# mLSTM recurrence: the reciprocal root of each chunk's sums on GpSimd (one pow) or on ScalarE (Ln and Exp)

### Which function is being tuned?

```python
def step(carry, inp):
    C, n, m = carry
    ...
    num = jnp.einsum('bhls,bhsd->bhld', qk, vb) + w_inter[..., None] * jnp.einsum('bhvd,bhld->bhlv', C, qb)
    den = jnp.sum(qk, axis=-1) + w_inter * jnp.einsum('bhd,bhld->bhl', n, qb)
    h = num / jnp.maximum(jnp.abs(den), jnp.exp(-m_row))[..., None]
    ...
# behind the scan
m_hf = m_hf * lax.rsqrt(jnp.mean(m_hf * m_hf, axis=-1, keepdims=True) + EPS)
mlstm_o = jax.nn.sigmoid(mo) * (merge_heads(m_hf) * g_mlstm_head[l])
```

### What was edited?

Ln and Exp of each chunk are replaced by one tensor_tensor on GpSimd, RR to the power of a tile NH that holds -0.5. It stands in GpSimd's program behind the products of its chunk, and waits for the sum of that chunk (s_tt). One memset fills NH, and the counts of s_cinit go from 8 to 9.

```diff
+                NH = sbt(ph, "NHm", 4, F32)
...
                 def pool_m():
                     pool.memset(CT[:], 0.0).then_inc(s_cinit, 1)
+                    pool.memset(NH[:], -0.5).then_inc(s_cinit, 1)
...
                                 pool_cd(c + 1)
                             if c + 2 < c0 + 8:
                                 pool_wk(c + 2)
+                            pool_r(c)
                             if half == 1 and c - c0 < 4:
...
                 def act_r(c):
-                    act.wait_ge(s_tt, c + 1)
-                    act.activation(RR[:, c * 4:(c + 1) * 4], RR[:, c * 4:(c + 1) * 4], AF.Ln).then_inc(s_rr, 1)
-                    act.wait_ge(s_rr, 2 * c + 1)
-                    act.activation(RR[:, c * 4:(c + 1) * 4], RR[:, c * 4:(c + 1) * 4], AF.Exp, scale=-0.5).then_inc(s_rr, 1)
+                    pass
+
+                def pool_r(c):
+                    pool.wait_ge(s_tt, c + 1)
+                    pool.tensor_tensor(RR[:, c * 4:(c + 1) * 4], RR[:, c * 4:(c + 1) * 4], NH[:, 0:4], ALU.pow).then_inc(s_rr, 2)
```

More of the change, by code:

```diff
@@ L822, in pool_m @@
                             pool.wait_ge(s_gca, 4)
-                            pool.wait_ge(s_cinit, 8)
+                            pool.wait_ge(s_cinit, 9)
                         else:
@@ L952, in pe_m @@
                             else:
-                                pe.wait_ge(s_cinit, 8)
+                                pe.wait_ge(s_cinit, 9)
                             for h in range(4):
@@ L1113, in dve_g_b @@
                     dve.wait_ge(s_gcp, 2)
-                    dve.wait_ge(s_cinit, 8)
+                    dve.wait_ge(s_cinit, 9)
                     dve.tensor_scalar(RWP[0][0:1, 36:100], PS[7][0:1, 128:192], 0.0, None, ALU.max).then_inc(s_gcd, 1)
```

### What did one profiled run look like?

One profiled execution on the slowest core, in us unless ns is written; L12 is line 12 of the kernel. 1 busy time (PEld: TensorE's weight loads), 2 busy tenths in 40 slices (PEclk: granted clock), 3 DMA queues, 4 the chain that ended last, 5 costly groups with the idle time before them and its releaser, 6 DMA issues.

```text
span 1022.9 us, 17602 instructions; the slowest of 8 cores (1018.0 to 1023.3 us)
## 1 busy us (share of the span) xinstructions
PE 912.2 (89%) x6070; PEld 468.7 (46%) x6070; DVE 562.5 (55%) x746; ACT 533.3 (52%) x865; POOL 296.8 (29%) x283
## 2 busy tenths in 40 slices
PE   0499999999989679876896999999999999999997
PEld 0144557777744444353443444444444444444443
DVE  6345631221147577685885677777777777222222
ACT  2276359999945455454896544545444454211111
POOL 5000012210024643480464345444444432100000
PEclk9699999999999889997997999999999999999999
DMA  9975029780015002052893354554323221232331
GB/s 186 204 158 134 2 39 137 113 144 3 2 32 135 12 2 41 1 84 83 243 253 123 52 83 74 82 83 69 47 40 42 33 40 62 79 127 102 105 124 62
DMA packets 36164, 87.85 MB, mean 86 GB/s; under 512 B 3696, under 2 KB 3984, under 8 KB 35824
## 3 DMA queue, kind: packets, MB, share of 16 engines
q0 software_dynamic: 21456, 41.59, 26.6%
q1 hardware_dynamic: 14624, 45.15, 13.5%
HBM read 111.12 MB, written 16.79 MB: 125 GB/s over the span
## 4 chain that ended last, share of the span: by engine, by line
PE 72%; ACT 6%; DVE 6%; issue 6%; DMA 4%; another core or an unknown queue 4%; POOL 1%; DVEq 0%; ACTq 0%; SPq 0%; POOLq 0%
PE ps L1389 30%; PE ps L1465 15%; PE ps L449 6%; PE ps L882 6%; PE ps L356 3%; PE ps L466 3%; PE ps L894 3%; PE ps L364 2%; DMA sb_VA<-wada 2%; DVE sb_Ym L1174 1%; ACT sb_jkC L1303 1%; ACT sb_jkC L1311 1%; PE ps L1292 1%; DMA sb_OT<-xT 1%
## 5 line engine op out<-in xcount | busy, mean ns | idle before, releaser
L1389 PE MATMUL ps<-sb_BIGA,sb_AR 128*128 128x512 bf16 x1408 | 305.8, 381 | 0.0
L1422 DVE SCALAR_TENSOR_TENSOR sb_AR<-ps,sb_smalls,sb_AR 128x1024 f32<-128x1024 f32 (+2 forms) x176 | 225.7, 1283 | 87.8 <-ACT sb_AR L1398 78.6
L1389 PEld LDWEIGHTS ps<-sb_BIGA,sb_AR 128*128 128x128 bf16 x1408 | 138.2, 98 | 167.2 <-issue 2.4
L1398 ACT ACTIVATE sb_AR<-ps,sb_smalls 128x1024 f32<-128x1024 f32 x88 | 106.0, 1205 | 158.9 <-PE ps L1389 158.9
L1465 PE MATMUL ps<-sb_wd,sb_G 128*128 128x512 bf16 x704 | 152.1, 379 | 0.0
L554 ACT ACTIVATE sb_ptf<-ps 128x512 bf16<-128x512 f32 (+1 forms) x288 | 135.1, 834 | 2.8 <-PE ps L449 1.9
L1376 POOL TENSOR_TENSOR sb_G<-sb_AR 128x2048 bf16<-128x2048 f32 x22 | 99.7, 4531 | 71.1 <-DVE sb_AR L1422 71.1
L1465 PEld LDWEIGHTS ps<-sb_wd,sb_G 128*128 128x128 bf16 x704 | 68.9, 98 | 83.1
L449 PE MATMUL ps<-sb_AR,sb_KZ 128*128 128x512 bf16 (+1 forms) x320 | 104.2, 345 | 1.3 <-ACT sb_VA L489 0.9
L466 PE MATMUL ps<-sb_VA,sb_ptf 128*128 128x65 bf16 x1088 | 79.4, 193 | 2.0 <-issue 1.6
L1501 DVE SCALAR_TENSOR_TENSOR sb_BIGA<-ps,sb_ssE,sb_BCE 128x1024 f32<-128x1024 f32 x16 | 20.5, 1283 | 109.8 <-ACT sb_ssE L1494 109.8
(11 more groups left out here) (177 smaller groups left out, 1105.6 us busy)
## 6 DMA issues: line engine op xcount, KB each, us to landing
sb_AR<-wup POOLq DMA_DIRECT2D x44, 256.0 KB, 3.9
sb_wa<-wada POOLq DMA_DIRECT2D x36, 256.0 KB, 4.9
sb_OT<-xT SPq DMA_DIRECT2D x4, 2048.0 KB, 16.6
sb_xtC<-x SPq DMA_DIRECT2D x16, 512.0 KB, 5.7
x1s<-sb_x1C SPq DMA_DIRECT2D x16, 512.0 KB, 6.7
sb_BIGA<-x1s SPq DMA_DIRECT2D x16, 512.0 KB, 4.0
out<-sb_BIGA SPq DMA_DIRECT2D x16, 512.0 KB, 2.9
sb_FW<-wfm POOLq DMA_DIRECT2D x24, 256.0 KB, 6.2
```

Of the source, the lines that this page charges most:

```text
L1389: ii = pe.matmul(PS[4 * (w % 2) + blk], W[w % 4][:, kc * 128:(kc + 1) * 128], hblk(kc, blk), start=(kc == 0), stop=(kc == 7))
L1398: act.activation(ACC[w % 3][:, hf * 1024:(hf + 1) * 1024], PSALL[:, o + hf * 1024: o + (hf + 1) * 1024], AF.Identity, bias=smalls[:, C_FCB ...
L1422: dve.scalar_tensor_tensor(ACC[w % 3][:, lo:hi], PSALL[:, o + lo - sh: o + hi - sh], smalls[:, C_FCW + ch * 3 + tap: C_FCW + ch * 3 + tap ...
```

### How fast was the old version?

| | before |
|---|---|
| time, median of 2 | 1026.78 us (1026.75 to 1026.8) |
| the profiled execution | 1026.1 us, span of its slowest core 1023.3 us |
| spans of the cores | 1018.0 to 1023.3 us |
| busy, whole span: PE, DVE, ACT, POOL | 89%, 55%, 52%, 29% |
| first recurrence (342 to 380 us): PE, DVE, ACT, POOL busy | 26.03, 32.33, 21.15, 23.55 of 38.00 us |
| second recurrence (432 to 476 us) | 27.05, 33.43, 23.77, 26.58 of 44.00 us |

### Faster or slower?

Run time went up by 0.64%.

The changed kernel takes 1033.4 us (1032.85 to 1033.96, 2 runs) against 1026.78 us: ratio 1.0064, 95% interval 1.0045 to 1.0084, so about 6.6 us slower. The profiled execution took 1032.85 us; its cores span 1024.5 to 1031.3 us.

What follows compares the result with a forecast made beforehand. The prediction took the recurrence's VectorE and GpSimd loop as the bound, 4.95 us a step. A step of 4.4 us plus the power gave +0.2 us over 15 steps: 1026.8 + 3 = 1030 us, range 1020 to 1048.

Steps and rivals of the forecast that it cites:

- ScalarE is not the limit: Recurrence: removing ScalarE's Ln and Exp wins little, as VectorE waited for the Exp in three steps only, 2.2 us in all.
- The sum of a chunk is no longer held by VW's product: Each recurrence step: the addition into RR no longer meets GpSimd's product of VW, giving back 0.92 us.
- The loop then runs through GpSimd: Each recurrence step: signal 0.1, power X, three products 3.1, 1.24 to the addition's end; 4.4 + X against 4.95 us.
- Break-even at a power of 0.5 us: Each recurrence step: 4.4 us plus the power equals the earlier 4.95 us when the power takes about 0.5 us.
- The power's price: GpSimd in the recurrence: a power on four elements a partition estimated at 0.5 to 1.0 us.
- The table load in the next stage: Stage after the recurrence: exponential tables are now loaded there, perhaps 0 to 1 us more.
- the prediction's own sum: Recurrence: a step of 4.4 us plus the power against 4.95, taken over 15 steps.
- The 3 us: Whole kernel: growth of 0.2 us a step over 15 recurrence steps, added to 1026.8 us.

Runs made afterwards that it cites:

- E2: Not a run: the tile that takes EPS * max(den^2, floor), written by two tiny VectorE operations, the square and the maximum.

### Why was the prediction right in its direction and in its loop, and wrong in its sum?

The main cause first. The change makes GpSimd wait for each chunk's sum before it starts its next three products (VW, CD and WK), and puts a power of 1.02 us in front of them. So the products come later in the step. In the first recurrence they then meet two tiny VectorE operations, the square and the maximum that write the tile E2 (EPS * max(den^2, floor)), and each of the two is held until a product ends: the step is 5.12 us instead of 4.2 to 4.5. In the four steps of the second recurrence in which GpSimd also issues two loads, the issues stand behind the power as well, and GpSimd's own work fills the step: 5.23 of 5.41 us. Shown by two runs. The kernel before with nothing but this wait and a power whose result nobody reads had the changed kernel's steps, 5.12 us in the first recurrence and 5.42 where loads are issued, and was 0.55% slower (changed kernel: 0.64%). The changed kernel without the two VectorE operations had steps of 4.16 to 4.33 us in the first recurrence, where the 0.36 us less of VectorE's own work would have given 4.76, but still 5.20 us in three of the steps with loads, where GpSimd had no gap left; as a whole it was 0.16% faster than before.

1. **ScalarE is not the limit, and little is won by taking its Ln and Exp away: right.** VectorE waited for the Exp 2.2 us before, in three chunks, and waits for the power 3.5 us after, in three chunks. Behind the last sum of the recurrence nothing hides it: from there to the next stage it is 4.5 us, before 3.9.

2. **The sum of a chunk is no longer held by VW's product: right.** It took up to 1.08 us before on core 4 (up to 1.40 on core 5) and 0.16 to 0.22 after. This was forecast to give back 0.92 us a step. In the first recurrence there was much less to give back: its sums took 0.16 to 0.51 us in most steps, and its middle steps were 4.2 to 4.5 us, not 4.95. The prediction read one step of the second recurrence, one of those with loads, and took it for all.

3. **The loop then runs through GpSimd, for 4.4 us plus the power: right in kind, wrong as a sum.** The 4.4 were a signal of 0.1, three products of 3.1 and 1.24 from the end of WK's product to the end of the next sum. With the power that gives 5.42, and the steps with loads have 5.42, but by luck, as the terms are others: from start to start the power 1.00, two loads issued behind it 1.19, then three products 3.04, and 0.18 idle. The issues were left out of the sum. The first recurrence, which has none, took 5.12: from the sum's start 0.30 to the power, 1.0, 3.0, and 0.8 to the next sum's start. The 0.8 had been put at 1.24 to the sum's end, 1.08 to its start: it is shorter because now the second operation on E2, not the first, is the one that ends with WK's product.

4. **Break-even at a power of 0.5 us: wrong.** With the wait alone and no power at all the kernel was 0.30% slower (0.12 to 0.48), and with a multiplication of 0.20 us in the power's place 0.46% slower, where the sum gave a gain of 0.35 us a step. The step that failed is the straight line, a step of 4.4 us plus the time of the operation against 4.95. A hold is not a fixed cost: with the wait alone one operation was held to the end of the second product behind the one that it had met, 2.37 us, and the steps with loads took 5.99 us, longer than with the power (5.42). In the steps without loads the order is the expected one, 4.57 with nothing, 4.60 with 0.20 us, 5.12 with 1.02, but it starts above the 4.2 to 4.5 of before, so nothing is won there either.

5. **The power's price, 0.5 to 1.0 us: just missed, 1.02 us.** It costs by the column, 154 ns for each, upon about 0.42 us.

6. **The table load in the next stage, 0 to 1 us: right.** That stage was 0.9 us longer, and with the load put back into ScalarE's idle time of the recurrence 0.6 us of it came back. Where the other 0.3 us come from stays open. It is not only the load: the kernel before with the idle power, whose tables were loaded where they had been, had 82.45 us there, 0.4 more than before, with a granted clock of TensorE of 0.74 to 0.80 in the stage's first 10 us against 0.77 to 0.84 before. That the clock makes this difference is not shown.

7. **1030 us, slower by 3, with 1020 to 1048 as its range:** measured 1033.4, slower by 6.6. With the measured 1.02 us for the power the prediction's own sum gives some 7 us, 0.47 in each of 15 equal steps. That this is near 6.6 is luck: the steps were not equal. The second to fifth of the first recurrence grew by 0.65 to 0.91 us and its first shrank by 0.6, the first four of the second grew by 0.4 to 0.6, and the last three by 0.2, 0.04 and 0.56. The sum over the parts is 2.6 us in the first recurrence, 2.4 in the second (2.8 each over all eight cores), up to 0.5 behind each, and 0.9 in the next stage, 0.6 of it by the table load. The 3 us were short mostly by the power's size: 0.75 us was taken, 1.02 measured, which is some 4 us by that sum. The rest, too little growth in the first recurrence, too much in the last steps of the second, and the two ends left out, roughly cancelled.

The traces show which VectorE operations are held. The squares and maxima on E2, with two inputs in SBUF, took 0.75 and 0.89 us beside a product and 0.15 and 0.16 without one; the reduction, with one input, 0.67 to 0.69 with a product beside it or not, and the addition into CT, with one input in PSUM, 0.68 to 0.69 throughout. The Trainium skill has this rule in SBUF — State Buffer, section Who interferes with whom: a VectorE instruction with two SBUF inputs contends with a GpSimd instruction that reads SBUF. The trace agrees. The Trainium skill also says, on the same page in the section SBUF: two separate sides, that whoever of the two starts first gets the port pair for the whole instruction. By that a hold would end with the product that runs, as the other holds do; but the holds of 2.37 and 2.40 us lasted on through the two products that followed, and the measurement decides. Why they did stays open. It is not only where in a product the operation comes: in the changed kernel, 0.12 us into VW's product, one was let in at its end and another was held 1.97 us, to the end of the next. All holds past the end of the running product that these traces show, on any core, stand in the four steps of the second recurrence in which GpSimd issues loads; in the first recurrence one that came 0.79 us into CD's product, with WK's right behind, was let in at once when CD's ended (0.27 us, with the multiplication in the power's place). No run took the loads away, so that they cause it is not shown.

### What carries over to other kernels?

Moving a small dependent operation to an engine that looks idle makes that engine's other work wait for it, and the work then lands somewhere else: ask what it meets there, not only what the operation costs. Where VectorE and GpSimd work side by side, look in the timeline for tiny VectorE operations with long durations, and keep those with two SBUF inputs away from GpSimd's products, or give them to ScalarE. Read a step's length in each part of the loop before multiplying it, and list everything that stands behind a new wait, issues of loads too.

### What did the hardware show that was not expected?

- A power on GpSimd takes 0.58, 1.02 and 2.89 us for 1, 4 and 16 columns of 128 partitions; a multiplication of the same sizes 0.18, 0.19 and 0.21.
- A VectorE operation of 0.15 us was held for 2.40 us, past the ends of two GpSimd products to the end of a third, in three steps running with the multiplication in the power's place, and for 2.37 us in three steps running with the wait alone, on all eight cores.
- Holds past the end of the running product stand only in the four steps with issues of loads. In the kernel before, on one core, a sum that came while GpSimd was still issuing two loads was held 1.40 us, to the end of a product that started 0.31 us after it.
- Less work made a step with loads longer: 5.42 us with a power of 1.02 us, 6.03 with a multiplication of 0.20 us, 5.99 with nothing.
